# Second FFN of a macaron decoder layer: gate and up as seven block products over pre-added weight blocks

### Which function is being tuned?

```python
def half_ffn(x, g, w_gate, w_up, w_down):
    h = rmsnorm(x, g)
    return x + 0.5 * ((jax.nn.silu(h @ w_gate) * (h @ w_up)) @ w_down)
...
xp = half_ffn(xp, norm_ffn1[l], ffn1_w_gate[l], ffn1_w_up[l], ffn1_w_down[l])
...
xp = xp + mp
xs = xs + ms
xp = half_ffn(xp, norm_ffn2[l], ffn2_w_gate[l], ffn2_w_up[l], ffn2_w_down[l])
...
y_prompt = rmsnorm(xp, norm_final)
```

### What does the change do?

Gate and up of the second FFN are written as a product of 2 x 2 blocks: the two halves of D_MODEL against the two token halves, and gate and up as the two weight columns. The eight block products become seven, from sums and differences of blocks (15 sums in all, in the form of Strassen and Winograd). Four sums of weight blocks are made in DRAM: GpSimd issues four copies of 512 x 2816 floats (5.77 MB each) before the first FFN, and during it four transfers that add to them. Sums of activations are made on VectorE while `w_mix_out` runs, and sums of products on VectorE from the banks. The second FFN's weights come as 512-KB loads (4 chunks x 256 columns) in a ring of six; their low parts are made by VectorE in place of GpSimd. D_FF is taken in 8 + 8 + 6 chunks, with three down passes in place of two. The first FFN's and the mixer's own arithmetic is as it was. In the code, `S1` to `S4` are the summed weights, `g1`, `g2`, `u2` the plain blocks; all activations of the second FFN's gate and up are scaled by the norm's root after the product.

```diff
+F2_CHUNKS = (8, 8, 6)
+F2_GROUPS = (4, 4, 3)
+PRODUCTS = ("g1", "S2", "g2", "S3", "S1", "u2", "S4")
+FIRST_PRODUCTS = ("g1", "S1", "g2", "S2", "S3", "u2", "S4")
+EMPTIED = ("S2", "g2", "S3", "S1", "u2", "S4")
+FIRST_EMPTIED = ("S2", "S3", "S1", "g2", "u2", "S4")
+RING6 = 6
+AHEAD = 4
...
+        sums = [nc.dram_tensor(f"weight_sum{k + 1}", (DC // 2 * P, DFF), F32, kind="Internal").ap() for k in range(4)]
...
-            ffn_loads(L_F2, kview(a["ffn2_w_gate"][0]), kview(a["ffn2_w_up"][0]), a["ffn2_w_down"][0])
+            half_rows = {"g1": gate2[0:DCV], "g2": gate2[DCV:D], "u2": up2[DCV:D],
+                         "S1": sums[0], "S2": sums[1], "S3": sums[2], "S4": sums[3]}
+
+            def load6(n, src, k=4):
+
+                if n < 2:
+                    sp.wait_ge(lo_done, U_M4)
+                elif n < RING6:
+                    sp.wait_ge(lo_done, U_M4 + (6 if n < 4 else 8))
+                else:
+                    lo6_wait(sp, n - RING6)
+                sp.dma_start(raw6(n, k), src).then_inc(ring_loaded[n % RING6], 16)
...
+            sp.wait_ge(sums_added, 16 * 4)
+            first_chunk = 0
+            for ph in range(3):
+                for gr in range(F2_GROUPS[ph]):
+                    c0 = (first_chunk + 2 * gr) * P
+                    for name in products(ph, gr):
+                        load6(f2_load(ph, gr, name), kview(half_rows[name])[:, :, c0:c0 + 2 * P])
+                for dp in range(DC // 2):
+                    for q in range(2):
+                        r0, k = (first_chunk + 4 * q) * P, down_k(ph, q)
+                        load6(f2_down(ph, dp, q), kview(down2[r0:r0 + k * P])[:, :, 2 * P * dp:2 * P * (dp + 1)], k)
+                first_chunk += F2_CHUNKS[ph]
...
-            ffn_lo(U_F1)
...
+                pool.dma_start(sums[k], src, accum_op=ALU.add, max_dma_last_dim=8192).then_inc(sums_added, 16)
+
+            for k, src in enumerate((up2[0:DCV], gate2[0:DCV], gate2[0:DCV], gate2[DCV:D])):
+                pool.dma_start(sums[k], src).then_inc(sums_copied, 16)
+            u0 = U_F1
+            for part_, iters in enumerate((KA // 2, KB // 2)):
+                with pool.Fori(0, iters) as i:
+                    for j in range(4):
+                        lo(u0 + j, i, 4)
+                u0 += 4 * iters
+                if part_ == 0:
+                    pool.wait_ge(sums_copied, 16 * 4)
+                    add_to(0, up2[DCV:D])
+                    add_to(2, up2[0:DCV])
+                else:
+                    pool.wait_ge(sums_added, 16 * 3)
+                    add_to(3, sums[1])
+                with pool.Fori(0, 2) as i:
+                    for j in range(4):
+                        lo(u0 + j, i, 4)
+                u0 += 8
+                if part_ == 0:
+                    pool.wait_ge(sums_added, 16 * 2)
...
+            def hi6(n, k=4):
+
+                act.wait_ge(ring_loaded[n % RING6], 16 * (n // RING6 + 1))
+                if n >= RING6:
+                    act.wait_ge(grp_done, F2_G0 + n - RING6 + 1)
+                elif n >= 2:
+                    act.wait_ge(grp_done, group(U_M4 + 2 + n) + 1)
+                act.activation(split6(whi, n, k), raw6(n, k).rearrange("p k (e n) -> p e k n", e=2), ACT.Copy).then_inc(hi_done, 1)
...
+            def lo6(n, k=4):
+
+                dve.wait_ge(hi_done, U_F2 + n + 1)
+                tt(split6(wlo, n, k), raw6(n, k).rearrange("p k (e n) -> p e k n", e=2), split6(whi, n, k).bitcast(F32), ALU.subtract)\
+                    .then_inc(lo6_done, 1)
...
+            for ph in range(3):
+                for gr in range(F2_GROUPS[ph]):
+                    gi, c = f2_group(ph, gr), slice(2 * gr, 2 * gr + 2)
+                    for name in products(ph, gr):
+                        n = f2_load(ph, gr, name)
+                        if n >= 2:
+                            next_lo(n)
+                        if name == "g1":
+                            if gr:
+                                h2_low(ph, gr - 1)
+                            continue
+                        if name in ("S1", "g2") and gi == 0:
+                            continue
+                        dve.wait_ge(grp_done, F2_G0 + n + 1)
+                        if name == "S2":
+                            dve.wait_ge(s1_done, gi + 1)
+                            tt(s2[:, :, :], s1[:, :, :], B, ALU.subtract).then_inc(acc_free, 1)
+                            if gi == 0:
+                                dve.wait_ge(std_ready, 2)
+                                ms.did(dve.reciprocal(rr[:, :], nrr[:, :]))
+                        elif name == "g2":
+                            tt(gs[:, :, low], A, scale_of(low), ALU.mult).then_inc(acc_free, 1)
+                        elif name == "S3" and gi == 0:
+                            dve.wait_ge(acc_free, F2_G0 + f2_emptied(ph, gr, "S2"))
+                            ms.did(tt(s3[:, :, :], s2[:, :, :], E, ALU.subtract))
+                            tt(s1[:, :, :], s1[:, :, :], E, ALU.subtract).then_inc(acc_free, 1)
+                            ms.wait()
+                            dve.wait_ge(acc_free, F2_G0 + f2_emptied(ph, gr, "S3"))
+                            tt(nu[:, :, high], s3[:, :, :], C, ALU.add).then_inc(acc_free, 1)
+                            tt(gs[:, :, low], A, scale_of(low), ALU.mult).then_inc(acc_free, 1)
+                            ms.did(ts(nrr[:, :], rr[:, :], -0.5, None, ALU.mult))
+                        elif name == "S3":
+                            tt(s3[:, :, :], s1[:, :, :], B, ALU.subtract).then_inc(acc_free, 1)
+                        elif name == "S1":
+                            dve.wait_ge(acc_free, F2_G0 + f2_emptied(ph, gr, "S3"))
+                            tt(nu[:, :, high], s3[:, :, :], C, ALU.add).then_inc(acc_free, 1)
+                        elif name == "u2":
+                            tt(nu[:, :, low], s1[:, :, :], B, ALU.subtract).then_inc(acc_free, 1)
+                            dve.wait_ge(acc_free, F2_G0 + f2_emptied(ph, gr, "u2"))
+                            dve.wait_ge(silu_done, DFC + 2 * gi + 1)
+                            tt(h2f[:, c, low], gs[:, :, low], nu[:, :, low], ALU.mult)
+                        else:
+                            tt(s2[:, :, :], s2[:, :, :], C, ALU.add).then_inc(acc_free, 1)
+                            dve.wait_ge(acc_free, F2_G0 + f2_emptied(ph, gr, "S4"))
+                            tt(gs[:, :, high], s2[:, :, :], scale_of(high), ALU.mult).then_inc(g2n_ready, 1)
+                    dve.wait_ge(silu_done, DFC + 2 * gi + 2)
+                    tt(h2f[:, c, high], gs[:, :, high], nu[:, :, high], ALU.mult).then_inc(h_ready, 1)
+                for dp in range(DC // 2):
+                    for q in range(2):
+                        n = f2_down(ph, dp, q)
+                        next_lo(n)
+                        if dp == 0 and q == 0:
+                            h2_low(ph, F2_GROUPS[ph] - 1)
+                    for e in range(2):
+                        d, k = 2 * dp + e, (4, 0)[dp % 2] + 2 * e
+                        if e == 0:
...
+                        tt(two(tmp[6][:, :]), bank[:, k:k + 2, 0:HT], two(nrr[:, :]), ALU.mult).then_inc(down_ev, 1)
+                        dve.wait_ge(down_ev, DC * ph + d + 1)
...
+            def product(ph, gr, name):
+
+                n, gi = f2_load(ph, gr, name), f2_group(ph, gr)
+                first, open_ = gi == 0, name in ("g1", "S2", "S1") or name == "S3" and gi == 0
+                k0 = 6 if name in ("S2", "S3", "u2") else 4 if name in ("g1", "g2") else 0
+                if name == "S3" and first:
+                    k0 = 2
+                xh_, xl_ = {"g1": (b1h, b1l), "S1": (t1h, t1l), "g2": (b2h[:, 0], b2l[:, 0]), "S4": (b2h[:, 1], b2l[:, 1]),
+                            "S2": (th[:, 0], tl[:, 0]), "S3": (th[:, 1], tl[:, 1]), "u2": (th[:, 2], tl[:, 2])}[name]
+                lo6_wait(pe, n)
+                if name in ("g1", "S2", "S1") and gi:
+                    if gr:
+                        pe.wait_ge(acc_free, F2_G0 + f2_emptied(ph, gr - 1, {"g1": "g2", "S2": "u2", "S1": "S4"}[name]))
+                    else:
+                        pe.wait_ge(down_ev, down_emptied(ph - 1, 3 if name == "S1" else 2))
+                elif name in ("g1", "S2", "S1"):
+                    pe.wait_ge(acc_free, group(U_M4 + {"g1": 5, "S2": 6, "S1": 7}[name]) + 1)
+                elif name == "g2":
+                    pe.wait_ge(s1_done, gi + 1)
+                elif name == "S3":
+                    pe.wait_ge(f2_ms, 1) if first else pe.wait_ge(acc_free, F2_G0 + f2_emptied(ph, gr, "S2"))
+                elif name == "u2":
+                    pe.wait_ge(acc_free, F2_G0 + f2_emptied(ph, gr, "S2" if first else "S3"))
+                else:
+                    pe.wait_ge(acc_free, F2_G0 + f2_emptied(ph, gr, "S1"))
+                for e in range(2):
+                    for k in range(4):
```

(236 more changed lines are left out.)

55 lines of the change are left out of this document (32 added, 23 removed).

### Where does the old version spend its time?

How to read it: one execution, slowest core, us unless ns; L and a number is a source line. 1 busy time by engine, 2 the same in 40 slices (tenths; PEclk the granted TensorE clock), 3 DMA queues, 4 the chain that set the end, 5 groups by cost and what they waited for, 6 DMA issues and landing times.

```text
span 1396.0 us, 27324 instructions
## 1 busy us (share of the span) xinstructions
PE 1361.8 (98%) x11604; PEld 1306.7 (94%) x11604; DVE 624.9 (45%) x952; ACT 519.4 (37%) x804; POOL 551.4 (39%) x277
## 2 busy tenths in 40 slices
PE   6999999999999999999989999999999999999998
PEld 5999899999999999999755589999999999999997
DVE  4777333330142476548577722226733340033352
ACT  5767522221122322124477743333344331122321
POOL 4330344453344443442054434445354444344440
PEclk9999999999999999999999999999999999999999
DMA  8531122341223361343444432323222342122311
GB/s 297 218 120 61 61 91 90 105 136 61 61 91 93 110 219 61 94 125 119 131 160 182 152 91 91 91 90 121 91 91 90 105 132 65 61 90 90 113 38 62
DMA packets 116564, 151.73 MB, mean 109 GB/s; under 512 B 4662, under 2 KB 111386, under 8 KB 114260
## 3 DMA queue, kind: packets, MB, share of 16 engines
q1 hardware_dynamic: 113820, 117.17, 26.7%
q0 software_dynamic: 2448, 33.56, 6.4%
q10 hardware_dynamic: 232, 0.09, 0.0%
HBM read 147.05 MB, written 7.95 MB: 111 GB/s over the span
## 4 chain that ended last, share of the span: by engine, by line
PE 91%; ACT 3%; DVE 2%; DMA 1%; POOL 1%; issue 1%; SPq 0%; ACTq 0%; DVEq 0%
PE bank L1754 76%; PE bank L1691 6%; PE bank L1616 4%; DMA w<-w_cmpv 1%; PE bank L1880 1%; POOL sm L684 1%; PE bank L1907 1%; ACT sm L929 1%; PE bank L1953 1%; ACT XT1h L784 0%; DVE tmp L1109 0%; PE bank L1938 0%; DVE kt L1406 0%; ACT XT0h L784 0%; ACT yr L1053 0%
## 5 line engine op out<-in xcount | busy, mean ns | idle before, releaser
L605 POOL TENSOR_TENSOR wlo<-raw,whi 128x1024 fp32r<-128x1024 f32 (+3 forms) x181 | 456.6, 2524 | 645.5 <-ACT whi L741 645.2
L741 ACT ACTIVATE whi<-raw 128x1024 fp32r<-128x1024 f32 (+3 forms) x182 | 196.2, 1080 | 663.6 <-PE bank L1754 657.4
L1754 PE MATMUL bank<-xh,whi 128*128 128x260 f32 x2016 | 407.5, 283 | 0.5 <-DVE vcS L1085 0.4
L1754 PE MATMUL bank<-xh,wlo 128*128 128x260 f32 x2016 | 406.7, 283 | 0.0
L1754 PE MATMUL bank<-xl,whi 128*128 128x260 f32 x2016 | 406.0, 283 | 0.0
L1754 PEld LDWEIGHTS bank<-xh,whi 128*128 128x128 f32 x2016 | 311.6, 189 | 1.5 <-DVE vcS L1085 0.5
L1754 PEld LDWEIGHTS bank<-xh,wlo 128*128 128x128 f32 x2016 | 311.2, 189 | 0.0
L1754 PEld LDWEIGHTS bank<-xl,whi 128*128 128x128 f32 x2016 | 310.4, 188 | 0.0
L1168 DVE TENSOR_TENSOR tmp<-bank,rr 128x520 f32<-128x520 f32 x88 | 61.6, 700 | 283.8 <-PE bank L1754 283.5
L1754 PE MATMUL bank<-hl,whi 128*128 128x260 f32 x704 | 141.8, 283 | 0.0
L1754 PE MATMUL bank<-hh,wlo 128*128 128x260 f32 x704 | 141.7, 282 | 0.0
(11 more groups left out here) (341 smaller groups left out, 1727.9 us busy)
## 6 DMA issues: line engine op xcount, KB each, us to landing
raw<-ffn_w_gate SPq DMA_DIRECT2D x22, 1024.0 KB, 5.3
raw<-ffn_w_up SPq DMA_DIRECT2D x22, 1024.0 KB, 5.3
raw<-w_mix_in SPq DMA_DIRECT2D x17, 1024.0 KB, 5.2
raw<-ffn_w_down SPq DMA_DIRECT2D x8, 1536.0 KB, 6.6
raw<-ffn_w_down SPq DMA_DIRECT2D x8, 1280.0 KB, 6.0
GB<-state_win_kv SPq DMA_DIRECT2D x8, 512.0 KB, 5.7
raw<-w_mix_out SPq DMA_DIRECT2D x4, 1024.0 KB, 5.2
win_kv_sample<-state_win_kv SPq DMA_DIRECT2D x1, 4088.0 KB
```

Of the source, the lines that this page charges most:

```text
L605: pool.tensor_tensor(tile(wlo, w, k, u), raw_tile(u), tile(whi, w, k, u).bitcast(F32), ALU.subtract)\
L741: act.activation(dst, src, ACT.Copy).then_inc(hi_done, 1)
L1754: ins = pe.matmul(acc(g)[:, h, :], w[:, u % WS, c, :], x[:, h * HT:(h + 1) * HT], start=(c == 0 and n == 0), stop=(c == k - 1 and n == 2))
```

### What were the times without the change?

| | |
|---|---|
| profiled execution | 1397.77 us, span 1396.0 us |
| TensorE matmul (PE) | 1361.8 us busy, 98%, 11604 matmuls |
| VectorE (DVE) | 624.9 us, 45% |
| ScalarE (ACT) | 519.4 us, 37% |
| GpSimd (POOL) | 551.4 us, 40% |
| chain that ended last | PE 91%, ACT 3%, DVE 2%, DMA 1% |
| granted TensorE clock | 0.996 of full speed |
| DMA | 151.73 MB, mean 109 GB/s |
| first-FFN weight loads | 1024 KB, median 5.3 us from issue to landing, longest of any raw load 14.8 us |
| one copy within DRAM | 4088 KB (`win_kv_sample`), issued at 487.84 us |

### What did the forecast say?

TensorE alone was taken to set the second FFN's time: 1399.6 - 31.6 (matmuls) + 3 (waits) + 5 (start) + 1 (end) + 2 (adding transfers) = 1379 us, range 1365 to 1412.

### What happened to the run time?

Slower: a run takes 1.2% more time than it did.

The kernel after takes 1416.55 us in the median of four runs (1415.76 to 1417.68), before 1399.71: ratio 1.0124, 95% interval 1.0112 to 1.0137. The profiled execution of after took 1417.68 us, that of before 1397.77, so their traces lie 20 us apart and the medians 17.

The account below looks back on a forecast made before the run.

Parts of the forecast that it names:

- 264 matmuls leave TensorE, 31.6 us: Second FFN's gate and up: 2112 matmuls become 1848, so 264 leave TensorE at 0.1196 us each, saving 31.6 us.
- The sums are off the path if the loads keep their pace: First FFN: copies ready just in time, adds have some 85 us until GpSimd waits; likeliest loss 2 us.
- an older copy within DRAM: Basis for the copies' rate: 4.2 MB took about 32 us beside weight loads, 130 GB/s, and TensorE didn't stop.
- The other side: First FFN: adds at half the copy's rate, GpSimd holds low parts back, TensorE stands some 60 us; about 1440 us; slower 0.22.
- Waits between the engines in the second FFN: VectorE's and ScalarE's work fits behind a group's 20.1 us, but waits between them leave little room; 3 us for all groups.
- start 5: Second FFN's start: the 3.4-us reciprocal precedes the first group's combinations, TensorE waits for a bank; with ring fill some 5 us.
- end 1: The end was said to lose 1 us.

### Why was the prediction wrong?

The main cause of the slower kernel is that the eight transfers which make the weight sums fill the DMA engines during the first FFN, for 74 us and 66 us without a gap, so that its weight loads land up to 53.5 us after issue in place of 6.8; ScalarE, which splits the weights, stands up to 34 us for a load, and TensorE stands 17.4 us for split weights and 5.7 us for h, which ScalarE had to split behind such a load, and then runs on a lower clock. With all eight transfers left out and the second FFN's work unchanged, the kernel took 1387.85 us in place of 1416.55: they cost 28.7 us, the copies 9.1 and the adds 19.6.

- *264 matmuls leave TensorE, 31.6 us.* Right: 11604 became 11340, at the same pace (418 or 419 in a full 50-us window before and after).
- *The sums are off the path if the loads keep their pace; I allowed 2 us.* This step failed, and it turns the outcome: the loads didn't keep their pace, and the sums cost 28.7 us. I took the rate of an older copy within DRAM, 130 GB/s at a DMA share of 0.6, beside which TensorE didn't stop. The new copies moved 23.1 MB in 74 us (110 to 184 us), 312 GB/s, at a share of 1.0. I asked only whether they would be ready in time, which a faster copy makes better; that a faster copy takes the engines from the loads I didn't price. The older copy differed in another way too: SyncE issued it, on the queue of the weight loads themselves, and GpSimd the new ones, on another queue; which of the two made the difference no run tells. The profile before had a sign that even that copy held loads up: the 512-KB loads beside it took 8.8 us (median), the loads of `w_conv_out`, of the same size, 3.4. The Trainium skill's "DMA: Bandwidth & Descriptors" states, under "Issuing engines are not separate DMA queues", that transfers of all issuing engines run on the same 16 DMA engines; the trace agrees with its share of 1.0 and loads of 24 to 54 us.
- *The other side: slow adds make GpSimd hold the low parts back, 1440 us.* The direction and the adds as the costlier part were right, and their rate was 0.56 of the new copies', near the half that I had put; but that half was of the older copy's rate, 11.5 MB in 175 us, and they took 66 us, 175 GB/s. The mechanism was another, so the right direction here is luck. GpSimd never waited for a sum; it waited for ScalarE's high parts, and ScalarE stood up to 34 us for a load. With the copies alone, where nobody waits for a sum in the first FFN, TensorE still lost 9.1 us.
- *Neither side priced how late a load may land.* With the same eight transfers started at spread points the kernel took 1393.33 us. In the changed kernel a single add from 371 us on, 35 us long, cost nothing, and two in a row, 66 us long, cost two stops. The length of the full stretch alone doesn't decide it: with the transfers at the old points but the adds in pieces of 2 KB, the engines were full from 290 to 410 us and TensorE lost nothing there, for the loads landed after 16.5 us in place of 30.9. With the transfers spread, of two single adds that started beside loads of down weights one cost 5.6 us and the other nothing, though ScalarE stood for a load for 10.3 us at the first and 16.2 us at the second: at the first the split of h stood behind the late load in ScalarE's order, at the second ahead of it. No run changed that order in the first FFN, so this last cause is read from the trace and not tested.
- *Waits between the engines in the second FFN, 3 us; start 5; end 1.* Mis-sized: about 11.6, 7 and 3.4 us. I added up each engine's work in a group (16.3 us on VectorE, which fits in 20.1; its low part took 1.22 us where I had put 1.25) and treated the two engines' orders as free of each other. But ScalarE made the next load's high part behind the split of h, VectorE stood 2.1 us for it, and the group became 20.97 us. That one high part put ahead, the second FFN fell from 366.3 to 354.7 us and the kernel, with the spread transfers, from 1393.33 to 1381.57. What is left of its loss, 354.7 - 347.6 = 7.1 us, lies mostly in the first groups: in its first 50 us (1005 to 1055 us) that kernel has 368 matmuls where 418 fit, 6.0 us. The 3.4-us reciprocal stands there; that it is the cause was not tested, and no run took up the 3.4 us at the end.

The sum of the parts in the traces: 31.6 saved, of which the waits in the second FFN leave 15.0; 31.5 lost in the first FFN and 3.4 at the end, which makes the trace 19.9 us longer.

### What carries over to other kernels?

Work that is moved off the path into transfers is only off it if the loads of that stage still land in time: compare how late a load lands beside the transfers with how late it may land. Two things brought that down here: starting the large transfers one at a time with gaps, and, for accumulating transfers, small pieces. When a combination crosses two engines, write down the order of each and follow the chain through both; that each engine's sum of work fits says nothing of it. An engine whose next instruction waits for a load holds everything behind it, so put the part that others wait for ahead of it.

### What did the runs show of the hardware that I had not expected?

- A copy within DRAM ran at 312 GB/s (23.1 MB in 74 us) and an accumulating transfer at 175 GB/s (11.5 MB in 66 us), both with the DMA engines busy all the time (share about 1.0); whether the engines or the memory behind them set these rates no run tells. Beside them a load of 1 MB took up to 24.3 us in place of 5.4, and a load of 1.5 MB up to 53.5 us in place of 6.8.
- Pieces of 2 KB in place of 8 KB in the adds let the same loads land after 16.5 us in place of 30.9 (medians) and removed both stops of TensorE beside them; in the copies, pieces of some 4 KB in place of some 40 KB left the longest load at 26.1 us against 24.3. The Trainium skill's "DMA: Bandwidth & Descriptors", under "Queues, rings and completion order", states that each engine takes turns between its queues packet by packet and drains a whole packet before it switches. The adds agree with it if such a piece is what the page calls a packet, which no run here shows; the copies don't show it, and no run here tells why.
- After TensorE stood still for 6.6 us (180 to 190 us) the granted clock averaged 0.65 in the next 10 us, a mix of its two levels, 1.2 and 2.4 GHz: 53 matmuls took 9.17 us of busy time, where a full 10-us window at full clock holds 86. Of the 31.2 us that the first FFN lost, TensorE was idle for 23.1 us in the 10-us windows; the other 8 us are such slow matmuls, by subtraction.
